# RMS norms of a two-block model: first column groups on unscaled x, the factor applied on eviction; layer norms' first pieces split directly

**Trace summary.** The page is one execution under the profiler, slowest core; times in us unless marked ns, Lnnn a source line. Parts: engine busy times, 40 slices in busy tenths (PEclk is TensorE's granted clock), DMA queues, the critical chain, the costliest instruction groups (busy, mean ns, idle before and its releaser), DMA issues. The chain is left out here.

```text
span 3202.6 us, 57713 instructions
## 1 busy us (share of the span) xinstructions
PE 3072.0 (96%) x26094; PEld 2614.1 (82%) x26094; DVE 2129.8 (67%) x2024; ACT 1527.5 (48%) x1406; POOL 173.9 (5%) x292
## 2 busy tenths in 40 slices
PE   8999999999999999999999999999999899789896
PEld 7888888888888887578888888888686788657785
DVE  5555766666546566557777887555675557998785
ACT  4343654454434543646555555334554534434652
POOL 0000000000000000000400000000400000002220
PEclk9999999999999999999999999999999999899998
DMA  8665355555655445444866666563444555554331
GB/s 288 205 204 197 133 210 211 199 198 193 227 197 199 157 161 182 165 154 149 282 216 220 231 218 243 199 209 121 171 159 168 185 174 183 176 185 167 123 132 62
DMA packets 295479, 596.79 MB, mean 186 GB/s; under 512 B 11825, under 2 KB 16049, under 8 KB 295105
## 3 DMA queue, kind: packets, MB, share of 16 engines
q1 hardware_dynamic: 287616, 564.22, 50.8%
q0 software_dynamic: 7616, 28.87, 2.4%
HBM read 577.32 MB, written 15.73 MB: 185 GB/s over the span
## 5 line engine op out<-in xcount | busy, mean ns | idle before, releaser
L1500 DVE TENSOR_TENSOR WL<-WF,WH 128x2048 bf16<-128x2048 f32 x533 | 1208.3, 2289 | 665.2 <-ACT WH L1010 665.0
L531 PE MATMUL PSG<-XH,WH 128*128 128x256 bf16 x5648 | 1545.6, 274 | 33.5 <-DVE WL L1500 12.0
L531 PE MATMUL PSG<-XL,WH 128*128 128x256 bf16 x5648 | 1545.2, 274 | 0.0
L531 PE MATMUL PSG<-XH,WL 128*128 128x256 bf16 x5648 | 1544.9, 274 | 0.0
L1010 ACT ACTIVATE WH<-WF 128x2048 bf16<-128x2048 f32 x533 | 999.7, 1899 | 606.7 <-PE PSG L531 369.6
L531 PE MATMUL PSG<-SCR,WH 128*128 128x256 bf16 x4480 | 739.5, 273 | 0.0
L531 PEld LDWEIGHTS PSG<-XH,WH 128*128 128x128 bf16 x5648 | 554.2, 98 | 114.6 <-issue 42.4
L531 PE MATMUL PSG<-SCR,WL 128*128 128x256 bf16 x2240 | 612.0, 273 | 0.0
L531 PEld LDWEIGHTS PSG<-XL,WH 128*128 128x128 bf16 x5648 | 554.0, 98 | 68.3 <-issue 0.6
L531 PEld LDWEIGHTS PSG<-XH,WL 128*128 128x128 bf16 x5648 | 554.0, 98 | 66.4
L531 PEld LDWEIGHTS PSG<-SCR,WH 128*128 128x128 bf16 x4480 | 439.2, 98 | 56.5 <-issue 0.3
(11 more groups left out here) (242 smaller groups left out, 1711.5 us busy)
## 6 DMA issues: line engine op xcount, KB each, us to landing
WF<-ffn_w_up SPq DMA_DIRECT2D x176, 1024.0 KB, 5.9
WF<-ffn_w_down SPq DMA_DIRECT2D x88, 1024.0 KB, 5.1
WF<-ab_w_in SPq DMA_DIRECT2D x56, 1024.0 KB, 5.1
WF<-a_w_in SPq DMA_DIRECT2D x48, 1024.0 KB, 5.8
WF<-cd_w_in SPq DMA_DIRECT2D x48, 1024.0 KB, 5.2
WF<-a_w_out SPq DMA_DIRECT2D x16, 1024.0 KB, 5.1
WF<-kv_w_k SPq DMA_DIRECT2D x16, 1024.0 KB, 5.1
WF<-b_w_q SPq DMA_DIRECT2D x16, 1024.0 KB, 5.2
```

Of the source, the lines that this page charges most:

```text
L531: return nc.tensor.matmul(o, lhsT, rhs, start=start, stop=stop, skip_group_check=True)
L1500: tt(l, w, h, ALU.subtract).then_inc(s_lo, 1)
```

**Starting point.**

- median of 3 runs: 3209.49 us (3207.93 to 3212.22)
- the profiled execution's own time: 3203.91 us
- its span in the profile: 3202.6 us
- TensorE busy: 3072.0 us (96%)
- VectorE busy: 2129.8 us (67%)
- ScalarE busy: 1527.5 us (48%)
- GpSimd busy: 173.9 us (5%)
- mean granted TensorE clock: 0.985

**Reference program.**

```python
def layer_norm(x, g, b):                       # four times in the first block
    mu, var = mean(x), mean((x - mu) ** 2)
    return (x - mu) * rsqrt(var + 1e-5) * g + b

def rmsnorm(x, g):
    return x * rsqrt(mean(x * x) + 1e-6) * g

def second_block(h, ...):
    h = h + ab_layer(rmsnorm(h, norm_g[0]))    # z = hn @ ab_w_in -> qa ka va qb kb vb g_low gate
    h = h + cd_layer(rmsnorm(h, norm_g[1]))    # z = hn @ cd_w_in -> u qd fd idd gate
    return rmsnorm(h, final_g)
```

**Patch.** For both inner RMS norms, the first column groups (kb, g_low and qb; or both u groups) take x * g, not yet multiplied by the factor, split into halves. VectorE multiplies the factor in when it evicts those groups. Meanwhile x * g * r is computed and split again, four tiles at a time, beside the last of these groups, and the later groups take that. The squares of the first RMS norm are summed beside kb, by VectorE reductions and four matmuls, instead of by sixteen matmuls ahead of it; the dummy matmuls of both norms go. For the second norm, tiles 8 to 15 come first in u and fd, and x * g is split from the third group of ab_out on. Where a group waits for x, it now does high·high and low·high matmuls of a tile after XH, and waits for XL only before the third. The last layer norm makes its pieces of x in the small sizes too, as x * g split straight away, and the other three make XH of their first two tiles straight from the normalized tile, with weight and bias in the same instruction.

```diff
     add("kb", w, 3584)
+    add("glow", w, 5120, width=16, rows=[0])
     add("qb", w, 3072)
-    add("glow", w, 5120, width=16, rows=[0])
...
-            add(name, w, col + 512 * j)
+            add(name, w, col + 512 * j, rows=(1024, 1536, 0, 512) if name in ("u", "fd") else None)
...
+        LATE = (8, 12, 0, 4)
+        X_RMS, X_SCALED = (4 + 3 * PIECES, 8 + 4 * PIECES), (4 + 4 * PIECES, 12 + 4 * PIECES)
+        N_SCALED = (4 * PIECES, 4 * PIECES + 4)
+        def x_scaled(k):
+            order = LATE if k else (0, 4, 8, 12)
+            return [(s_xl, X_SCALED[k] + order.index(n // 4 * 4) + 1) for n in range(NT)]
         def x_ready(phase):
             if phase == 0:
                 return [(s_xl, k // 4 + 1) for k in range(NT)]
+            if phase == 5:
+                return [(s_xl, X_RMS[1] + LATE.index(k // 4 * 4) + 1) for k in range(NT)]
...
+                        if ready and ready[k] and ready[k][0] is s_xl:
+                            if ready[k] != seen:
+                                nc.tensor.wait_ge(s_xh, ready[k][1])
+                            for o, first, ab in sums:
+                                mm(o, *ab[0], first, False)
+                                mm(o, *ab[2], False, False)
+                            if ready[k] != seen:
+                                seen = ready[k]
+                                nc.tensor.wait_ge(*seen)
+                            for o, first, ab in sums:
+                                last = mm(o, *ab[1], False, sp)
+                        else:
+                            if ready and ready[k] != seen:
+                                seen = ready[k]
+                                if seen:
+                                    nc.tensor.wait_ge(*seen)
+                            for o, first, ab in sums:
+                                for n in range(3):
+                                    last = mm(o, *ab[n], first and n == 0, sp and n == 2)
...
-            for g in range(4):
-                nc.tensor.wait_ge(s_sq, 20 + g + 1)
-                sum_tiles(1, SQF[g % 2], g == 0, g == 3).then_inc(s_tile, 1)
-            fill(32)
+            def rms_sums():
+                yield from idle(7)
+                sum_features(24, 1, True, False)
+                sum_features(25, 1, False, False)
+                yield
+                yield
+                sum_features(26, 1, False, False)
+                sum_features(27, 1, False, True)
...
+            side.add(rms_sums())
+            for name, rate_flow in (("kb", None), ("glow", gla_decay), ("qb", None), ("vb", gla), ("ka", None),
                                     ("qa", dilated)):
                 for n, gi in enumerate(stage[name]):
-                    gemm(gi, xh, xl, x_ready(4) if name == "kb" else None, row_major=name == "vb", rate=3)
+                    gemm(gi, xh, xl, {"kb": x_ready(4), "vb": x_scaled(0)}.get(name), row_major=name == "vb", rate=3)
...
-            side.drain()
-            fill(32)
...
-                gemm(gi, xh, xl, x_ready(5) if n == 0 else None, rate=3)
+                gemm(gi, xh, xl, None if n else x_ready(5), rate=3)
             s5_flow = side.add(s5())
             side.add(hgrn())
             for name in ("fd", "qd"):
-                for gi in stage[name]:
-                    gemm(gi, xh, xl, rate=3)
+                for n, gi in enumerate(stage[name]):
+                    gemm(gi, xh, xl, x_scaled(1) if name == "fd" and n == 0 else None, rate=3)
...
+                if r == 0 and g == 3:
+                    weighted_high(1, 12, 4)
                 act(SQ[g % 2], tiles(g), ACT.Square).then_inc(s_sq, 1)
+                if r == 0 and g == 2:
+                    weighted_high(1, 8, 4)
+                if r == 0 and g == 3:
+                    weighted_high(1, 0, 4)
+                    weighted_high(1, 4, 4)
...
+                    if L < 3 and p < 2:
+                        act(XH[:, a, :], XA[:, a, :], ACT.Identity, bias=pr("ln_b", 16 * L + a),
+                            scale=pr("ln_g", 16 * L + a)).then_inc(s_xh, 1)
+                        if p == 0:
+                            continue
+                        nc.scalar.wait_ge(s_pre, 2 * L + 2)
+                        for k in range(2):
+                            t = own.mark(act(XA[:, k, :], XA[:, k, :], ACT.Identity, bias=pr("ln_b", 16 * L + k),
+                                             scale=pr("ln_g", 16 * L + k)))
+                        nc.scalar.wait_ge(a_own, t)
+                        continue
                     for k in range(a, a + n):
                         t = own.mark(act(XA[:, k, :], XA[:, k, :], ACT.Identity, bias=pr("ln_b", 16 * L + k),
                                          scale=pr("ln_g", 16 * L + k)))
                     nc.scalar.wait_ge(a_own, t)
-                    if SQ is None:
+                    if L < 3:
                         act(XH[:, a:a + n, :], x, ACT.Copy).then_inc(s_xh, 1)
                     else:
-                        if p >= 2:
-                            nc.scalar.wait_ge(s_tile, 8 + p - 1)
-                        act(SQ[p % 2], x, ACT.Square).then_inc(s_sq, 1)
-            def rms_norm(k, XN):
-                side.drain()
-                nc.scalar.wait_ge(s_tile, 12 + k)
+                        weighted_high(0, a, n)
...
+            def weighted_high(k, a, n):
+                for i in range(a, a + n):
+                    t = act(XH[:, i, :], XA[:, i, :], ACT.Copy, scale=pr("norm", 16 * k + i))
+                t.then_inc(s_xh, 1)
+            def rms_root(k):
                 act(STAT[:, 3, :], PB[:, 1, 0:T], ACT.Sqrt, bias=cn("eps6")).then_inc(s_sqrt, 1)
-                if XN:
-                    for p, (a, n) in enumerate(EAGER):
-                        nc.scalar.wait_ge(s_nrm, 3 * PIECES + 4 + PIECES * k + p + 1)
-                        act(XH[:, a:a + n, :], XN[p % 2][:, 0:n, :], ACT.Copy).then_inc(s_xh, 1)
+            def scaled_high(k, p, a, gi, XN):
+                nc.scalar.wait_ge(s_nrm, N_SCALED[k] + p + 1)
+                nc.scalar.wait_ge(s_mm, groups[gi]["first"] + p + 1)
+                act(four(XH, a // 4), XN[p % 2], ACT.Copy).then_inc(s_xh, 1)
+            def rms_first(gi):
+                for g in range(4):
+                    if g >= 2:
+                        nc.scalar.wait_ge(s_sums, 24 + g - 1)
+                    act(SQF[g % 2], tiles(g), ACT.Square).then_inc(s_sq, 1)
+                    if g < 2:
+                        yield
+                yield from idle(7)
+                nc.scalar.wait_ge(s_sumrd, 28)
+                rms_root(0)
+                yield from idle(6)
+                for p in range(4):
+                    yield from idle(3)
+                    scaled_high(0, p, 4 * p, gi, XN0)
+            def rms_second(gi):
+                yield
+                yield
+                nc.scalar.wait_ge(s_tile, 9)
+                rms_root(1)
+                yield from idle(10)
+                for p, a in enumerate(LATE):
+                    yield from idle(3)
+                    scaled_high(1, p, a, gi, XN1)
...
-            rms_norm(0, XN0)
-            keep(stage["kb"][0], KB, 3)
-            keep(stage["qb"][0], QB, 3, scale=128.0 ** -0.5)
-            gi = stage["glow"][0]
-            ps = gemm(gi, rate=3)
-            nc.scalar.wait_ge(s_mm, done(gi))
-            act(GL[0:16, :], ps[0:16, 0, :], ACT.Copy).then_inc(s_evac[gi % 2], 1)
+            side.add(rms_first(stage["qb"][0]))
+            gemm(stage["kb"][0], rate=3)
+            gemm(stage["glow"][0], rate=3)
             side.add(gla_decay())
+            gemm(stage["qb"][0], rate=3)
...
+                    add_tiles(28 + 3 * r + g, SQ[g % 2])
+                    if r == 0 and g == 2:
+                        weighted_low(1, 0, 8, 4)
...
+            def weighted_low(k, p, a, n):
+                nc.vector.wait_ge(s_xh, X_RMS[k] + p + 1)
+                for i in range(a, a + n):
+                    t = stt(XL[:, i, :], XA[:, i, :], pr("norm", 16 * k + i), XH[:, i, :], ALU.mult, ALU.subtract)
+                t.then_inc(s_xl, 1)
...
+                    if L < 3 and p < 2:
+                        nc.vector.wait_ge(s_nrm, PIECES * L + p + 1)
+                        ts(SUMS[:, p, :], XA[:, a, :], pr("ln_g", 16 * L + a), pr("ln_b", 16 * L + a),
+                           ALU.mult, ALU.add).then_inc(s_pre, 1)
+                        nc.vector.wait_ge(s_pre, 2 * L + p + 1)
+                        low_half(p, phase, a, 1, SUMS[:, p:p + 1, :])
+                    elif p and (L == 3 or p > 2):
+                        low(p - 1)
+                low(PIECES - 1)
...
+            def rms_factor(k):
                 rr = STAT[:, 3, :]
                 nc.vector.wait_ge(s_sqrt, 4 + k + 1)
                 t = own.mark(nc.vector.reciprocal(rr, rr))
                 nc.vector.wait_ge(v_own, t)
-                pieces = EAGER if phase else GROUPS
-                for p, (a, n) in enumerate(pieces):
```

(136 more changed lines are left out.)

**Predicted.** TensorE was taken to bound the kernel, idling around the RMS norms behind a serial ScalarE and VectorE chain. 12 + 3.5 + 4.5 = 20 us off 3209.5 gave 3190 us, range 3180 to 3200.

**After the run.** The kernel needs nearly the same time, 0.19% less.

Over 14 runs each, the changed kernel took 3201.93 us in the median (3192.93 to 3205.81) and the kernel before 3207.69 us (3204.64 to 3212.73): a ratio of 0.9981, with a 95% interval of 0.9973 to 0.9988. That is about 6 us, 0.19%, less than a third of the 20 us that were forecast; 3201.93 us lies above the range of 3180 to 3200. The profiled execution took 3198.59 us, with a span of 3197.3 us.

A forecast was written before the change was run, and what follows sets the result against it.

The forecast's parts named there:

- First norm: Last layer norm to kb: kb starts near 2182 instead of 2200.3, 18 us removed, some comes back, net 12 us.
- The mis-sized term: In kb's third chunk of matmuls: TensorE waits 5 to 6 us for the sums of squares.
- Second norm: Between ab_out and u: 6.5 of the 8.5 us gap go, 3 us are lost delaying the scan, net 3.5 us.
- half of TensorE's lead would survive to the scan: Behind u: VectorE work that doesn't fit beside u delays the scan by 3 us, leaving 3.5 of 6.5 us.
- Layer norms: Three places: earlier first piece and two of three matmuls after XH save about 1.5 us each, 4.5 in all.
- an earlier first matmul shortens the stage: At three layer norms: starting on an earlier first piece, before XL, saves about 1.5 us each.
- The strongest way to the other side: VectorE, about 25 us more work near both norms, falls behind; later TensorE waits exceed savings: 3215 us; slower 0.02.

**Why the forecast of 3190 us was too low.**

Forecast were 20 us less: 12 from the first RMS norm, 3.5 from the second and 4.5 from the layer norms. Measured were about 6 us (3207.69 to 3201.93, ratio 0.9981, 0.9973 to 0.9988). The direction was right and the size was not. By the traces the layer norms missed by 6.4 us, the first norm by 3.4, and the second by 4.4 up to the start of the scan.

**The main cause.** The gain is that of the first RMS norm: with the second norm and the layer norm pieces put back as they were, and only the order of the three matmuls behind a wait changed beside it, the kernel took 0.9975 (0.9966 to 0.9985) of the time before, against 0.9981 for the whole change. The layer norms cost 1.9 us by the traces where 4.5 were to be gained, and the second norm's lead of TensorE is used up when the scan starts. In both, TensorE starts earlier and loses it at a later wait, because VectorE, on which that wait hangs, got work added.

**First norm: mechanism right, gain 8.6 us and not 12.** kb was forecast to start 18 us earlier, and did: from the dummy matmuls to kb 5.1 us, where it was 23.1. What comes back was put at 6 us and is 9.4, nearly all inside kb, which takes 30.4 us (2184.91 to 2215.34), where a group took 21.6 before (43.2 us for two, 2200.28 to 2243.46). Of the 8.8 us between them 4.4 are the sums of squares with their waits: VectorE's four reductions take 7.48 us at 2204.56, 1.9 each, and the fp32 matmuls of the sums are work of TensorE inside kb, which the forecast had put nowhere. Some 1.7 us are a stretch at the lower clock (0.83 over 2190 to 2200 us), and the rest, 2.7 us, are waits for pieces of x, which ScalarE and VectorE make. The mis-sized term is thus what kb pays: forecast as 5 to 6 us of pure wait for the sums, measured as 1.9 us of such wait, 2.5 us of the sums' matmuls, and 4.4 us of clock and pieces. The split holds for this execution: in the kernels with parts put back the wait for the sums was 3.5, 3.5 and 3.0 us, where the clock fell later, and 1.9 in the one without the second product. The Trainium skill, "VectorE: DVE Perf Modes", section "Rules for kernel authors", calls tensor_reduce the slowest VectorE operation. The trace agrees for this one beside a tensor_tensor (1.93 against 1.22 us for 128x1024 fp32), but not in general: a TENSOR_TENSOR_SCAN of that size took 2.29 us, and a RECIPROCAL of a quarter of it 1.75 us.

**Second norm: the step that failed is that half of TensorE's lead would survive to the scan.** The forecast had 3 of 6.5 us lost to it. The hole of 8.5 us ahead of u did go. But the scan's start is set by VectorE, and VectorE does the scaling and splitting of x a second time, 1.67 and 1.22 us for four tiles with a wait of 1.12 us for ScalarE between them, once for each chunk of the second u group; with the 2.29 us of the weights' low half and its wait of 0.57 us that makes a period of 6.8 us, where TensorE takes 5.2 for a chunk. So the eviction of u ends at 2684.18, TensorE waits 5.35 us for it, and the fourth piece (2686.29 to 2690.3) then stands ahead of the scan's first product. From VectorE's last eviction of ab_out to that product it takes 57.5 us, where it took 56.6. With the second product x * g * r and its split left out (fd and the groups behind it then take x * g without the factor) that is 47.3 us, the wait is gone, and the kernel takes 0.9961 (0.9948 to 0.9975) of the time before, against 0.9981 (0.9973 to 0.9988) for the change: about 6 us more, by intervals that touch and traces 6.3 us apart. That is what the second product costs, on VectorE and ScalarE together.

**Layer norms: the step that failed is that an earlier first matmul shortens the stage.** 4.5 us less were forecast; the traces show 0.8, 0.4 and 0.8 us more. TensorE did start 0.9 us earlier behind the first norm (361.92, against 362.57 with 0.25 us of shift). But its wait for tiles 4 to 7, by way of ScalarE, and behind them the side flow's product and the weights' low halves, hang on the chain of VectorE, and the direct split put two TENSOR_SCALARs of 0.41 us ahead of all of it. With the pieces made as before, 0.0, -0.8 and 0.0 us are left at the three norms, and the kernel took 0.9976 (0.9967 to 0.9985). The -0.8 is what the new order of the matmuls leaves, two of three on XH before XL is there. At the first norm it shortens TensorE's waits for x from 3.2 to 1.8 us, but the next wait, for a product of VectorE for the side flow, grows from 1.3 to 2.1, and nothing is left.

**The strongest way to the other side**, VectorE so far behind that later waits eat more than all of it (3215 us), did not come: the delay took the gain of the layer norms and, up to the scan, that of the second norm, but not that of the first.

**What stays open.** Whether the second norm's change is worth anything in the time of the whole kernel. With it undone the kernel took 0.9992 (0.9983 to 1.0001), 3.5 us above the whole change and as much as was forecast for it, but with the layer norms undone as well, undoing it moved nothing (0.9975 against 0.9976). The traces say that it costs 0.3 to 2.6 us up to the scan (57.5 and 58.2 us with it, 57.2 and 55.6 without). Counted to 106 us behind the scan's start it is 163.3 and 165.6 us with it, 166.3 and 164.8 without, and 162.4 in the kernel before, so there the sign is open. Nor does any run say why the two kernels that have the old second norm take 2.4 and 3.9 us longer over this than the kernel before. The traces also differ by up to 6 us in stretches that none of these edits touch and in which TensorE's clock was granted at 0.83 in one and 1.00 in the other. If an edit moves where the clock falls, that would be a part of its price; no run here separates that.

**What to carry to other kernels.**

When TensorE idles behind a serial chain, starting it earlier pays only if the next wait doesn't hang on the engine that paid for the early start: follow that engine, here VectorE, to its next product that TensorE needs, and add up what the change puts ahead of it. Work that is done twice so that a first use can start sooner (here scaling and splitting x, 2.9 us of VectorE for four tiles) should have room before the next consumer in order; count it per chunk, with the waits between two engines that hand it to each other, against the time of a chunk on the busy engine. A stage's shift between two traces resolved 0.1 us at the layer norms and only 2 to 4 us at the RMS norms, where the clock fell inside the stage at different times, while the runs of one 3.2 ms kernel spread by 7 to 13 us. So take a stage's shift from several kernels that share the stage, and read the granted clock beside it.

**What was unexpected of the hardware.**

Reducing four tiles to one over the outer index, 128x1024 fp32 to 128x256, took 1.93 us on VectorE, and adding or multiplying two tensors of 128x1024 fp32 took 1.22. The Trainium skill, "VectorE: DVE Perf Modes", section "The perf-mode tier table", puts both in the same 1x mode; by the trace this reduction, whose summed elements lie 256 apart, took 1.6 times as long. Another reduction of the changed kernel takes the maximum over elements that lie side by side:

```profile
L1598 DVE TENSOR_REDUCE SUMS<-SCR x22: 1894/1930/1968, 325.8 to 3169.6; 128x256 f32<-128x1024 f32 x22
L1919 DVE TENSOR_REDUCE SCR<-SCR x12: 686/686/686, 1132.0 to 2536.2; 128x2 f32<-128x512 f32 x12
```

It took 0.69 us for 128x512, as a tensor_tensor of that size does (0.69 us). So it is not the reduction as such that is slower. Whether it is the stride, the many short sums or the addition, no run here separates.

The 14 runs of the changed kernel span 13 us, more than twice what the change brings. The clock is one source of it that the traces show: with the second norm put back TensorE ran at 0.83 of its clock in 2500 to 2520 us, and with the layer norm pieces put back too, with the same instructions there, at 1.00. The Trainium skill, "TensorE: Matmul & The Clock Gate", section "What's actually happening", says that the number of matmuls at the low level varies between runs of one kernel; these are runs of different kernels, so they only agree with it.
